# Modulation rows of a hybrid decoder block: fourteen of sixteen weight chunks summed on VectorE instead of TensorE

## The chip, the core and the metric

The kernel runs on one core of a Trainium2 chip. The metric is the device time of one execution in microseconds (us), as a median over runs. All tensors are float32. In the profile PE is TensorE (PEld its weight loads), DVE is VectorE, ACT is ScalarE, POOL is GpSimd, and SP is the engine that issues most transfers (SPq its queue).

## What is computed

A decoder block over 256 tokens of width 1024: six modulation vectors from a condition vector c, two token mixers side by side (a gated delta rule with four heads, and a gated linear recurrence), then a top-4-of-32 expert network, then a final norm. The part that the change touches is the first two lines; what it sits beside is the delta rule.

```python
c_act = jax.nn.silu(c)                       # (1, 1024)
mod = c_act @ w_ada[l] + b_ada[l]            # w_ada: (1024, 6144), so six rows of 1024
shift_m, scale_m, gate_m, shift_f, scale_f, gate_f = jnp.split(mod, 6, axis=-1)
h = rms_norm(x, norm_mix[l]) * (1.0 + scale_m) + shift_m
proj = h @ w_in[l]                           # all branches
...                                          # gated delta rule, RG-LRU, merge -> merged
x = x + gate_m * (merged @ w_out[l])
h = rms_norm(x, norm_ffn[l]) * (1.0 + scale_f) + shift_f
x = x + gate_f * moe_ffn(h, ...)             # 32 experts, 12.6 MB of weights each
```

Only shift_m and scale_m are needed at the start. The other four rows (gate_m, shift_f, scale_f, gate_f: the "second half") are needed after both mixers.

## The kernel before

**The stream of weights.** The list STREAM gives the order in which 1 MB chunks of the weights before the experts come into a ring of six slots: chunk n goes to slot n % 6, and SP waits for the release of chunk n - 6 (function release, L354) before it issues the load of n. SP takes them strictly in order. w_ada is cut into three parts of 2048 columns and eight chunks of 128 rows each, "ada" part k. Part 0 (shift_m, scale_m) comes first. The sixteen chunks of parts 1 and 2 come in pairs, one pair behind each of the last eight chunks of w_in (in12 to in19).

**A chunk on TensorE.** In ada (L469 to L482) the condition value of chunk k, repeated over 32 columns (c_bc), is the stationary operand, and the 128x2048 chunk is streamed in four pieces of 512 columns. Each piece goes to its own 32 partitions of one PSUM bank, and the eight chunks of a part accumulate there. The profile shows these matmuls at L477, eight records a chunk. After the eighth chunk, ada_rows on VectorE (L944, its instruction at L947) adds the bias and writes the rows to the tile mod in SBUF. After part 2, ScalarE's queue spreads the rows over partitions with 28 small transfers (rows_in), and SP waits for them before it loads the first expert.

**The level loop.** The delta rule needs the inverse of two triangular 128x128 matrices for each of four heads. It is built in levels 1 to 6 (the loop at L630 on TensorE, L1122 on VectorE, L1543 on ScalarE). A level on TensorE is X for both tiles, then PT and PU for both tiles (all at L510, function heads), then one projection chunk as filler (project(13 + level), L488), then one pair of ada chunks (L477). Beside it, ScalarE copies X out of PSUM (L1548) and takes the sigmoid of the projection (L1525), VectorE subtracts PT and PU from T and U (L1130, L1133), and GpSimd multiplies the masks for the next level (L1690, BM). TensorE's X of the next level waits for T and for the mask. In level 2 ada_rows(1) also runs on VectorE, in level 3 the scans of the recurrence (L1140) and a product (L1141). GpSimd and ScalarE prepare the scans' operands between the masks (L1699 to L1706, L1551).

**Before and behind the loop.** Two further pairs of ada chunks stand ahead of it: ada(1, (0, 1)) behind project(12), and ada(1, (2, 3)) behind project(13). Behind level 6 come vn0, S and kS with parts of in19 between them, then ada(2, (6,)) as filler while VectorE computes r from kS (L928, L1149), then vn1 and the outputs, then ada(2, (7,)). The branch products (L680), the output projection (L711), the router and the loop over the experts follow. The expert loop runs 34 items, of which 32 load weights (L418, 192 transfers of 2 MB in twelve slots).

Of the kernel before, what the change touches and what calls it, by code (L numbers as in the profile page):

```python
# [26 lines left out]
ALU = mybir.AluOpType  # L27
# [68 lines left out]
for _j in range(8):  # L96
    STREAM += [("in", IN_G + 256 * _j, 0)]
    STREAM += [("ada", 1 + (2 * _j) // KD, (2 * _j + a) % KD) for a in range(2)]
STREAM += [("branch", 256 * j, 0) for j in range(4)]
STREAM += [("out", 0, j) for j in range(4)]  # L100


# [57 lines left out]
def hybrid_block(nc, x, cond, w_ada, b_ada, norm_mix, norm_ffn, w_in, gdn_conv_w, gdn_a_log, gdn_dt_bias, gdn_norm_w,  # L160
# [3 lines left out]
    with ExitStack() as ctx:  # L164
# [70 lines left out]
        lru_a = view(lru_ws, 1024, (LT, SEQ))  # L235
        h2_flat = h2[:, :, :].rearrange("p t n -> p (t n)")
        lru_r, lru_i = view(h2_flat, 0, (LT, SEQ)), view(h2_flat, 1024, (LT, SEQ))

# [35 lines left out]
        def col(n, w=1):  # L274
# [35 lines left out]
        w_used = [sem(f"w_used{i}") for i in range(SLOTS // 2)]  # L310
        names = """const_in stage_in x_in bias_in bias_late masks_in ba_zero ba_in norm_in y_zero row_in gate_w_in
            router_in late_in b2_in b1_in o_read bias_ready bias_picked lin_ready dve_chain act_chain pool_chain sqrt_x xn_ready sig_c cb_ready ba_read sp_in sp_exp g_ready gbc_ready
# [41 lines left out]
        def release(n):  # L354

            kind, a, b = STREAM[n]
            if kind == "in":
                b, u = plan[f"in{[m for m in range(len(STREAM)) if STREAM[m][0] == 'in'].index(n)}"]
                return full[b], u + 1
            if kind == "branch":  # L360
                b, u = plan[f"bg{a // 256}"]
                return full[b], u + 1
            if kind == "ada" and b == KD - 1:
                b, u = plan[f"ada{a}"]
                return full[b], u + 1
            if kind == "out" and b == 3:
                b, u = plan["x11"]
                return full[b], u + 1
            before = [m for m in range(n + 1) if (STREAM[m][0] == "ada" and STREAM[m][2] < KD - 1)
                      or (STREAM[m][0] == "out" and STREAM[m][2] < 3)]  # L370
            return pre_used, len(before)
# [84 lines left out]
        def _(pe):  # L456
            position = [0]

            def next_chunk():
                n = position[0]  # L460
                position[0] += 1
                loads = sum(2 if STREAM[m][0] == "branch" else 1 for m in range(n % HALF, n + 1, HALF))
                pe.wait_ge(pre_loaded[n % HALF], 16 * loads)
                return ring[:, n % HALF, :]
# [4 lines left out]
            def ada(part, ks):  # L469

                name = f"ada{part}"
                for k in ks:
# [6 lines left out]
                    if k < KD - 1:  # L479
                        mm.then_inc(pre_used, 1)  # L480
                    else:
                        ended(mm, name)  # L482

            def project_part(n, w, part):
# [127 lines left out]
            project(12)  # L612
            ada(1, (0, 1))

# [8 lines left out]
            project(13)  # L623
            ada(1, (2, 3))
            for t in range(TT):
# [4 lines left out]
            for level in range(1, LEVELS):  # L630
# [4 lines left out]
                for t in range(TT):  # L635
                    wait_evac(pe, f"X{level}_{t}")
                    if level > 1:
                        wait_evac(pe, f"PU{level - 1}_{t}")
                    if level < LEVELS - 1:
                        heads(f"PT{level}_{t}", of(U, t), of(X, t))  # L640
                    heads(f"PU{level}_{t}", of(X, t), of(U, t))
                last_in = project(13 + level, range(4) if level < LEVELS - 1 else range(1))
                part, k = divmod(2 * (level + 1), KD)
                if level < LEVELS - 1:
                    ada(1 + part, (k, k + 1))

# [7 lines left out]
            wait_evac(pe, "S")  # L654
            heads("kS", of(knT, 1), of(state))
            ada(2, (KD - 2,))
            pe.wait_ge(S["r_ready"], 1)
# [262 lines left out]
        def _(v):  # L920
# [23 lines left out]
            def ada_rows(part):  # L944
# [3 lines left out]
                          f"ada{part}")  # L948

            ada_rows(0)  # L950
            wait_full(v, "modcol")
# [150 lines left out]
            for name, dst in (("knT1", knT[:, 1, :]), ("kbT1", kbT[:, 1, :]), ("qnT1", qnT[:, 1, :])):  # L1102
                wait_full(v, name)
                evacuated(v.tensor_copy(dst, bank_of(name)[:, :]), name)
            v.wait_ge(S["masks_in"], 16)

# [11 lines left out]
            for t in range(TT):  # L1118
                wait_full(v, f"qk{t}")
                evacuated(v.tensor_tensor(QKT[:, t, :], bank_of(f"qk{t}")[:, :], Dm[:, t, :], ALU.mult), f"qk{t}")  # L1120
            v.wait_ge(S["U0_ready"], TT)
            for level in range(1, LEVELS):  # L1122
                for t in range(TT):
# [9 lines left out]
                    evacuated(v.tensor_tensor(U[:, t, :], U[:, t, :], bank_of(name)[:, :], ALU.subtract), name)  # L1133
                if level == 2:
                    ada_rows(1)
                if level == 3:

# [3 lines left out]
                    v.tensor_tensor(xcT[:, :, :], xcT[:, :, :], ybT[:, :, :], ALU.mult).then_inc(S["lru_out"], 1)  # L1141
                    v.wait_ge(S["lru_out"], 1)


# [266 lines left out]
        def _(a):  # L1411
# [131 lines left out]
            for level in range(1, LEVELS):  # L1543
# [5 lines left out]
                if level == 2:  # L1549
                    a.wait_ge(S["lru_m"], 1)  # L1550
                    a.activation(xcT[:, :, :], xcT[:, :, :], ACT.Sqrt).then_inc(S["lru_sqrt"], 1)  # L1551
                if level < LEVELS - 1:
                    gate_sigmoid(13 + level)
# [176 lines left out]
```

## Time and profile before

| | before |
|---|---|
| median of 3 runs | 1290.08 us (1286.69 to 1291.59) |
| the profiled execution, its own time | 1288.24 us |
| its span, first to last instruction | 1286.4 us |
| mean granted TensorE clock | 0.996 |
| TensorE busy | 1198.5 us, 93% |
| VectorE busy | 434.8 us, 34% |
| ScalarE busy | 211.3 us, 16% |
| GpSimd busy | 41.4 us, 3% |
| L477, all 24 ada chunks | 192 matmul records, 26.4 us busy |

The profiled execution's own time is 1.84 us more than its span. Busy times of matmuls overlap, since they are pipelined, so what a group of matmuls costs is read from when the next group starts, which is what the chain of waits gives.

### The profile page before, as it was taken

How to read it: one execution, taken by the hardware profiler on the slowest of the kernel's cores; microseconds unless marked ns; L12 is line 12 of the kernel's file. 1: busy time of each engine (PE TensorE's matmuls, PEld its weight loads, DVE VectorE, ACT ScalarE, POOL GpSimd, SP SyncE). 2: the span in 40 equal slices, each digit the busy share in tenths (PEclk: the TensorE clock that was granted, in tenths of full speed). 3: DMA queues.
4: the chain of work that ended last, by engine and by line, in shares of the span. 5: the costliest groups of instructions: out<-in, count | busy, mean ns of one | idle time of the engine just before them, and what ended most of it. 6: DMA issues, size and time to landing. Idle time of an engine off the chain costs nothing.

```text
span 1286.4 us, 15242 instructions
## 1 busy us (share of the span) xinstructions
PE 1198.5 (93%) x5859; PEld 550.1 (43%) x5859; DVE 434.8 (34%) x893; ACT 211.3 (16%) x344; POOL 41.4 (3%) x32
## 2 busy tenths in 40 slices
PE   5999999999999999998899999998999999999986
PEld 2888888865333333333233333333333333333321
DVE  0574322335422433222234232233323223423223
ACT  1313421203111111111111111111111111111102
POOL 0001531000000000000000000000000000000000
PEclk9999999999999999999999999999999999999998
DMA  9944555697899999999959999999997899999994
GB/s 348 307 132 147 204 205 197 219 249 297 341 430 427 430 426 431 426 429 428 428 244 427 430 426 430 427 429 428 429 428 313 362 428 430 428 428 429 427 429 193
DMA packets 63688, 465.30 MB, mean 362 GB/s; under 512 B 7505, under 2 KB 32178, under 8 KB 36018
## 3 DMA queue, kind: packets, MB, share of 16 engines
q1 hardware_dynamic: 58448, 460.24, 87.0%
q10 hardware_dynamic: 5090, 4.49, 1.6%
q8 instruction: 16, 0.26, 0.1%
q0 software_dynamic: 128, 0.26, 0.1%
q14 instruction: 6, 0.05, 0.0%
HBM read 462.09 MB, written 1.05 MB: 360 GB/s over the span
## 4 chain that ended last, share of the span: by engine, by line
PE 63%; DMA 33%; ACT 2%; DVE 1%; issue 1%; SPq 0%; ACTq 0%; DVEq 0%
DMA ring<-in_w 31%; PE bank L814 24%; PE bank L488 11%; PE bank L895 10%; PE bank L510 3%; PE bank L865 3%; PE bank L778 2%; PE bank L680 2%; PE bank L711 2%; PE bank L785 2%; PE bank L477 2%; DMA ring<-in_w_ada 1%; ACT gatesT L1645 1%; PE bank L903 1%; PE bank L508 1%
## 5 line engine op out<-in xcount | busy, mean ns | idle before, releaser
L814 PE MATMUL bank<-ring,gatesT 128*64 128x512 f32 x2176 | 481.5, 595 | 27.3 <-DMA ring<-in_w 26.8
L814 PEld LDWEIGHTS bank<-ring,gatesT 128*64 128x64 f32 x2176 | 150.8, 137 | 331.3 <-issue 274.9
L895 PE MATMUL bank<-ring,gatesT 128*64 128x512 f32 x1088 | 242.4, 598 | 29.8 <-ACT gatesT L1645 29.8
L1350 DVE TENSOR_TENSOR ybT<-bank,modreg 128x512 f32<-128x512 f32 x68 | 43.8, 687 | 457.6 <-PE bank L814 457.6
L895 PEld LDWEIGHTS bank<-ring,gatesT 128*64 128x64 f32 x1088 | 77.9, 137 | 170.7 <-issue 170.7
L488 PE MATMUL bank<-hT,ring 128*128 128x256 f32 x640 | 140.8, 379 | 0.0
L488 PEld LDWEIGHTS bank<-hT,ring 128*128 128x128 f32 x640 | 120.4, 190 | 16.2 <-issue 0.4
L1640 ACT ACTIVATE gatesT<-gatesT 128x512 f32<-128x512 f32 x34 | 21.4, 631 | 506.6 <-DVE gatesT L1354 506.6
L1340 DVE TENSOR_TENSOR x_sb<-x_sb,bank 128x512 f32<-128x512 f32 x136 | 84.3, 682 | 3.1
L1366 DVE TENSOR_TENSOR gatesT<-bank,area 128x512 f32<-128x512 f32 x34 | 23.5, 692 | 179.4 <-PE bank L895 179.4
L865 PE MATMUL bank<-gatesT 64*128 64x512 f32 x280 | 69.6, 615 | 0.6 <-ACT gatesT L1650 0.6
L778 PE MATMUL bank<-h,gatesT 128*64 128x512 f32 x272 | 64.2, 592 | 0.1
L1650 ACT ACTIVATE gatesT<-bank 128x256 f32<-128x256 f32 x34 | 13.1, 384 | 248.2 <-PE bank L903 248.2
L1373 DVE STREAM_TRANSPOSE modreg<-xcT 128x512 f32<-128x512 f32 x68 | 44.4, 691 | 1.2
L865 PEld LDWEIGHTS bank<-gatesT 64*128 64x128 f32 x280 | 24.2, 186 | 44.8 <-issue 44.0
L1640 ACT ACT_TABLE_LOAD x33 | 42.3, 1283 | 1.6 <-issue 1.0
L778 PEld LDWEIGHTS bank<-h,gatesT 128*64 128x64 f32 x272 | 19.5, 137 | 38.6 <-issue 38.2
L510 PEld LDWEIGHTS bank<-area 128*128 128x128 f32 x272 | 31.2, 192 | 4.7 <-issue 4.2
L510 PE MATMUL bank<-area 128*128 128x128 f32 x272 | 32.3, 279 | 0.2 <-ACT area L1542 0.2
L477 PE MATMUL bank<-ring,small 128*32 128x512 f32 x192 | 26.4, 652 | 6.5 <-DVE small L937 4.3
L1645 ACT ACTIVATE gatesT<-bank 128x512 f32<-128x512 f32 x34 | 20.3, 597 | 64.1 <-PE bank L785 64.1
L785 PEld LDWEIGHTS bank<-cst,hT 128*128 128x128 f32 x136 | 19.0, 209 | 25.6 <-ACT hT L1643 25.0
(279 smaller groups left out, 701.5 us busy)
## 6 DMA issues: line engine op xcount, KB each, us to landing
ring<-in_w SPq DMA_DIRECT2D x192, 2048.0 KB, 19.9
ring<-in_w_ada SPq DMA_DIRECT2D x24, 1024.0 KB, 8.5
ring<-in_w_in SPq DMA_DIRECT2D x20, 1024.0 KB, 5.5
ring<-in_w_out SPq DMA_DIRECT2D x4, 1024.0 KB, 12.3
ring<-in_w_branch_gdn SPq DMA_DIRECT2D x4, 512.0 KB, 4.8
ring<-in_w_branch_lru SPq DMA_DIRECT2D x4, 512.0 KB, 5.9
area<-modreg ACTq DMA_DIRECT2D x28, 64.0 KB, 6.9
x_sb<-in_x SPq DMA_DIRECT2D x2, 512.0 KB, 5.4
```

Of the source, the lines that this page charges most:

```text
L477: mm = pe.matmul(bank_of(name)[32 * q:32 * q + 32, :], c_bc[:, k, :], w[:, 512 * q:512 * q + 512], start=k == 0, stop=k == KD - 1)
L488: mm = pe.matmul(bank_of(f"in{n}")[:, 256 * half:256 * half + 256], w[:, k, 128 * half:128 * half + 128], hT[:, k, :], start=k == 0, stop= ...
L510: mm = pe.matmul(bank_of(name)[:, s], lhsT(h), rhs(h), start=True, stop=True)
L778: mm = pe.matmul(bank[b][64 * half:64 * half + 64, :], sel[:, t, :], h2[:, t, 512 * half:512 * half + 512], start=t == 0, stop=t == TT - 1)
L785: mm = pe.transpose(bank[b][:, P * j:P * j + P], columns[j], ident)
L814: mm = pe.matmul(bank[bU[half]][64 * group:64 * group + 64, :], hsel[:, k % 4, C64 * (k // 4):C64 * (k // 4) + C64], w[:, at:at + 512], st ...
L865: mm = pe.matmul(bank[b][:, :], sgT[rows, P * t:P * t + P], y_sb[rows, :], start=True, stop=True)
L895: mm = pe.matmul(bank[bY][64 * group:64 * group + 64, :], actT[:, k % 4, 64 * (k // 4):64 * (k // 4) + 64], w[:, kk, 512 * group:512 * gro ...
L1340: ins = v.tensor_tensor(xs, xs, bank[bO[2 * t + half]][:, :], ALU.add)
L1350: ins = v.tensor_tensor(yb_flat[:, 512 * half:512 * half + 512], bank[bU[half]][:, :], bias_now[:, half, :], ALU.add)
L1373: ins = v.transpose(bias_now[:, half, :].rearrange("p (b f) -> p b f", f=32), b1_now[:, 16 * half:16 * half + 16, :].to_broadcast([P, 16, ...
L1640: a.activation(sig, glu, ACT.Sigmoid, scale=SW_ALPHA).then_inc(S["sig_ready"], 1)
```

## The change

For fourteen of the sixteen chunks (all of part 1, and 0 to 5 of part 2) TensorE does nothing any more. VectorE multiplies the whole 128x2048 chunk by the condition value of each partition and adds it to an accumulator of 128x2048 in SBUF (one instruction a chunk, the first of each part without the addition). Part 1's accumulator lies in the upper half of gatesT, part 2's in h2. When all chunks of a part are in, four matmuls with a stationary block of ones (32 columns) sum the accumulator over its partitions into the same bank as before. For part 1 that is the whole result; part 2 gets its chunks 6 and 7 on TensorE as before, on top of the sum. A summed chunk is released by the semaphore ada_taken, which also orders VectorE's accumulations.

The takes stand on VectorE behind the last evacuation of each stage: (1; 0, 1) before the stage of kk, (1; 2, 3) before level 1, (1; 4, 5) and (1; 6, 7) behind levels 1 and 2, (2; 0, 1), (2; 2, 3) and (2; 4, 5) behind levels 3, 4 and 5. ada_rows(1) moves from level 2 to level 3, ahead of the scans. ScalarE waits for ada1 before the sigmoid that overwrites the accumulator.

```diff
+SUMMED = 2 * KD - 2
+def summed(part, k):
+    return part > 0 and KD * (part - 1) + k < SUMMED
...
+            if kind == "ada" and summed(a, b):
+                return S["ada_taken"], KD * (a - 1) + b + 1
...
+            def ada_sum(part, value, stop):
+                pe.wait_ge(S["ada_taken"], value)
+                open_bank(pe, f"ada{part}")
+                for q in range(4):
+                    mm = pe.matmul(bank_of(f"ada{part}")[32 * q:32 * q + 32, :], ones[:, 0:32],
+                                   ada_acc[part - 1][:, 512 * q:512 * q + 512], start=True, stop=stop)
+                if stop:
+                    ended(mm, f"ada{part}")
...
             project(12)
-            ada(1, (0, 1))
...
             project(13)
-            ada(1, (2, 3))
...
+                if level == 3:
+                    ada_sum(1, KD, True)
                 last_in = project(13 + level, range(4) if level < LEVELS - 1 else range(1))
-                part, k = divmod(2 * (level + 1), KD)
-                if level < LEVELS - 1:
-                    ada(1 + part, (k, k + 1))
...
             heads("kS", of(knT, 1), of(state))
+            ada_sum(2, SUMMED, False)
             ada(2, (KD - 2,))
...
+            def ada_take(part, ks):
+                acc = ada_acc[part - 1]
+                for k in ks:
+                    n = STREAM.index(("ada", part, k))
+                    v.wait_ge(pre_loaded[n % HALF], 16 * len(range(n % HALF, n + 1, HALF)))
+                    w, c = ring[:, n % HALF, :], sil[:, k:k + 1]
+                    if k == 0:
+                        ins = v.tensor_scalar(acc, w, c, None, ALU.mult)
+                    else:
+                        v.wait_ge(S["ada_taken"], KD * (part - 1) + k)
+                        ins = v.scalar_tensor_tensor(acc, w, c, acc, ALU.mult, ALU.add)
+                    ins.then_inc(S["ada_taken"], 1)
...
+            ada_take(1, (0, 1))
             v.wait_ge(S["masks_in"], 16)
...
             v.wait_ge(S["U0_ready"], TT)
+            ada_take(1, (2, 3))
...
-                if level == 2:
+                if level < 3:
+                    ada_take(1, (2 * level + 2, 2 * level + 3))
+                if level == 3:
                     ada_rows(1)
-                if level == 3:
...
+                if 3 <= level < LEVELS - 1:
+                    ada_take(2, (2 * level - 6, 2 * level - 5))
...
+                if level == 3:
+                    wait_full(a, "ada1")
                 if level < LEVELS - 1:
                     gate_sigmoid(13 + level)
```

## Rows read from the trace of the kernel before

**Rows 1.** Page, part 2: busy tenths in 40 slices of the span, 32 us each.

```profile
PE   5999999999999999998899999998999999999986
PEclk9999999999999999999999999999999999999998
DMA  9944555697899999999959999999997899999994
```

**Rows 2.** Windows, 160 to 200: us; busy PE, PEld, DVE, ACT, POOL; clock; DMA; GB/s.

```profile
160.00:200.00 40.00, 40.00 (x263) 32.37 (x262) 11.47 (x16) 8.24 (x11) 11.69 (x8) 1.00 0.52 190
```

**Rows 3.** Chain of waits, 139 to 248: start us, us, what.

```profile
139.58 1.85 PE bank L477 x16
...
184.06 5.62 PE bank L510 x48
189.68 6.91 PE bank L488 x32
196.59 1.85 PE bank L477 x16
...
225.34 1.85 PE bank L477 x16
...
246.08 0.99 PE bank L477 x8
```

**Rows 4.** Timeline behind kS: start us, us, engine, line, operation [idle before <-releaser].

```profile
238.81 1.07 PE L477 MATMUL bank<-ring,small 128*32 128x512 f32 x8
238.92 0.69 DVE L928 TENSOR_TENSOR ring<-bank,small 128x512 f32<-128x512 f32 x1 [7.10 <-PE bank L510]
...
240.39 2.05 PE L510 MATMUL bank<-ring,area 128*128 128x128 f32 x16 [0.51 <-DVE ring L1149]
```

**Rows 5.** Lines by form, VectorE to 330 us: xcount, busy us, mean ns.

```profile
L928 DVE TENSOR_TENSOR ring<-ring,small 128x512 f32<-128x512 f32 x8 | 5.1, 687 | 0.1
...
L942 DVE TENSOR_SCALAR h<-x_sb,small 128x1024 f32<-128x1024 f32 x2 | 1.4, 750 | 0.0
...
L1183 DVE SCALAR_TENSOR_TENSOR area<-area 128x1024 f32<-128x1024 f32 x1 | 1.2, 1226 | 0.5 <-DMA area<-modreg 0.5
```

**Rows 6.** Timeline, VectorE, end of level 3 and start of level 4.

```profile
189.72 0.69 DVE L1133 TENSOR_TENSOR area<-area,bank 128x512 f32<-128x512 f32 x1
190.32 2.86 DVE L1140 TENSOR_TENSOR_SCAN xcT<-lru_ws,h 128x256 f32<-128x256 f32 x4
193.22 1.22 DVE L1141 TENSOR_TENSOR xcT<-xcT,ybT 128x1024 f32<-128x1024 f32 x1
201.58 0.69 DVE L1130 TENSOR_TENSOR area<-area,bank 128x512 f32<-128x512 f32 x1 [7.14 <-PE bank L510]
```

**Rows 7.** Timeline, GpSimd and VectorE where they overlap, and GpSimd's masks of one level.

```profile
143.47 1.53 POOL L1690 TENSOR_TENSOR area<-area,cst 128x512 f32<-128x512 f32 x1 [7.74 <-DVE area L1109]
...
144.08 1.47 DVE L1114 TENSOR_TENSOR area<-cst,area 128x512 f32<-128x512 f32 x1
```

**Rows 8.** Timeline, GpSimd alone: the longest preparation of the scans, masks for level 3.

```profile
161.10 3.64 POOL L1703 TENSOR_SCALAR xcT<-xcT 128x1024 f32<-128x1024 f32 x1
170.86 2.15 POOL L1690 TENSOR_TENSOR area<-area,cst 128x512 f32<-128x512 f32 x2 [6.12 <-PE bank L510]
```

**Rows 9.** Line L394, 90 to 240: landing of the sixteen ada loads.

```profile
DMA to landing us min/median/max: 4.7/6.9/9.6
```

**Rows 10.** Window 320 to 325, columns as in rows 2.

```profile
320.00:325.00 5.00, 4.22 (x23) 1.43 (x24) 2.44 (x12) 0.52 (x2) 0.00 (x0) 1.00 0.01 3
```

**Rows 11.** Waits of SP's queue, 240 to 480: us in total, times, longest us.

```profile
SPq L430 <- DMA area<-modreg: 15.3, 1, 15.3
```

**Rows 12.** Chain of waits, 460 to 660: the first wait for expert weights and its period.

```profile
472.16 23.89 DMA ring<-in_w
...
529.30 25.49 DMA ring<-in_w
...
554.84 3.68 PE bank L814 x16
```

More of the change, by code:

```diff
@@ L236, in hybrid_block @@
         h2_flat = h2[:, :, :].rearrange("p t n -> p (t n)")
+        ada_acc = (gatesT[:, KD:2 * KD, :].rearrange("p t n -> p (t n)"), h2_flat)
         lru_r, lru_i = view(h2_flat, 0, (LT, SEQ)), view(h2_flat, 1024, (LT, SEQ))
@@ L310, in hybrid_block @@
         w_used = [sem(f"w_used{i}") for i in range(SLOTS // 2)]
-        names = """const_in stage_in x_in bias_in bias_late masks_in ba_zero ba_in norm_in y_zero row_in gate_w_in
+        names = """const_in stage_in ada_taken x_in bias_in bias_late masks_in ba_zero ba_in norm_in y_zero row_in gate_w_in
             router_in late_in b2_in b1_in o_read bias_ready bias_picked lin_ready dve_chain act_chain pool_chain sqrt_x xn_ready sig_c cb_ready ba_read sp_in sp_exp g_ready gbc_ready
@@ L368, in release @@
                 return full[b], u + 1
-            before = [m for m in range(n + 1) if (STREAM[m][0] == "ada" and STREAM[m][2] < KD - 1)
+            before = [m for m in range(n + 1) if (STREAM[m][0] == "ada" and STREAM[m][2] < KD - 1
+                                                  and not summed(*STREAM[m][1:]))
                       or (STREAM[m][0] == "out" and STREAM[m][2] < 3)]
@@ L459, in next_chunk @@
             def next_chunk():
+                while STREAM[position[0]][0] == "ada" and summed(*STREAM[position[0]][1:]):
+                    position[0] += 1
                 n = position[0]
```

## The prediction

> **What bounds the kernel now.** I read the slices of the page first, for where each engine is busy, then the chain of waits, then the timeline of the stretch that the diff touches. The slices show three things [rows 1]: TensorE at 9 tenths or more in every slice but the first and a few, its clock at full speed (9 tenths or more granted, the 2.4 GHz level) in all but the last digit, and the transfers at 4 to 7 tenths in slices 2 to 7, where the change lies, and at 9 from slice 10 on. The window from 160 to 200 us says it sharply: TensorE 40.00 of 40 us, VectorE 11.47, ScalarE 8.24, GpSimd 11.69, transfers half busy [rows 2]. The chain of waits through the level loop is TensorE alone: 5.62 us for X, PT and PU, 6.91 us for the projection, 1.85 us for the pair of ada chunks, and again [rows 3]. So a level takes 14.38 us, and every us of TensorE's that goes there is a us off the path, as long as what it hid stays hidden.
>
> In the expert loop the bound changes. The first wait for expert weights in the chain stands at 472 us; from there a step is 25.5 us of transfer and 3.68 us of matmuls and waits of a few hundredths, 29.4 us an expert [rows 12]. A gain ahead of the loop survives this only if the stream of expert weights also starts earlier. That is a step of its own, below.
>
> **What TensorE loses.** Seven pairs of chunks go: behind in12, behind in13, and in levels 1 to 5. The chain has all seven as pieces of 1.85 us (the first at 139.58, the last at 225.34; two of them and the one in level 3 are shown) [rows 3]. 7 x 1.85 = 12.95 us. The busy time at L477 (26.4 us for 24 chunks on the page) is no measure of this, since the four pieces of a chunk overlap in the array; the next start is.
>
> **What TensorE gains.** Two groups of four matmuls, each 128 rows by 32 columns against 512, the very shape of one ada chunk. A lone chunk costs 0.99 us (246.08) [rows 3]. ada_sum(1) stands alone between PU of level 3 and project(16): 0.99 us, all on the path. ada_sum(2) stands ahead of ada(2, (6,)), and there TensorE waits anyway: ada(2, (6,)) starts at 238.81, VectorE needs until 240.34 for r, and TensorE sits idle for 0.51 us before vn1 at 240.39 [rows 4]. With the sum ahead of the chunk the two are a pair, 1.85 us, from about 238.90 to 240.75; vn1 then starts 0.36 us later than before instead of 0.99. If the two do not run as tightly as a pair it is 0.99 - 0.51 = 0.48. I take 0.36. The wait for ada_taken costs TensorE nothing there if the last take (level 5) is over, which it is by more than 10 us. Sum: 12.95 - 0.99 - 0.36 = 11.60 us less on TensorE. Bounds from the rows: 11.5 and 12.0 (both sums hidden in part, at 0.46 each).
>
> **What VectorE gains, and what covers it.** The trace has no instruction of 128x2048. Of the same kind it has a scalar_tensor_tensor of 128x1024 from SBUF at 1226 ns and two-input instructions of 128x512 at 687 ns [rows 5]. That is 1226 - 687 = 539 ns for 512 columns, so 1226 + 2 x 539 = 2.30 us for 2048. The first take of a part has one tensor input; the tensor_scalar of 128x1024 took 750 ns [rows 5], so 1.3 to 1.5 us for 2048, and certainly no more than 2.30. Twelve at 2.30 and two at 1.4 make 30.4 us, in pairs of 4.6 us (3.7 where a part begins), and with some hundredths between two for the semaphore 4.7 us.
>
> In a level VectorE has four evacuations of 0.69 us, 2.8 us, and so 7.5 us with a pair, in a level that will take 5.62 + 6.91 = 12.53 us. What matters is where the pair stands: behind the last evacuation. TensorE's next need of VectorE is T for X of the next level, and that evacuation lies ahead of the pair. The first instruction that queues behind the pair is the evacuation of PT of the next level. The narrowest place is level 3. There the last evacuation ended at 190.41, the scans and the product (2.86 and 1.22 us) ended at 194.44, and PT of level 4 was ready at 201.58 [rows 6]. Afterwards the last evacuation of level 3 ends 4 x 1.85 = 7.40 us earlier, at 183.0; ada_rows(1) waits for ada_sum(1) and ends at about 184.0; scans and product end at 188.1; the pair (2; 0, 1) ends at 191.9. PT of level 4 is ready 5 x 1.85 - 0.99 = 8.26 us earlier, at 193.3. So 1.4 us are free in the narrowest place and 5 us in the others. And being late there does not yet cost: TensorE needs that T only at X of the next level, behind another projection of 6.91 us. Cover for the takes: that projection. If it were gone, each pair would stand on the path with up to 4.7 us.
>
> **The loads.** Each chunk is released by VectorE instead of TensorE, and SP takes the releases in order, so a late take holds up the w_in chunk behind it. The loads of ada chunks land in 4.7 to 9.6 us [rows 9], and each is asked for two stages, 25 us, ahead of its use. The load of level 3's pair is issued when level 1's takes are done, at about 163 us (166 if they are held up), has landed by 176, and is used at 188; the other pairs are alike. What comes nearer is the need: the takes stand ahead of the projection, where TensorE's matmuls stood behind it. No load becomes a wait, by at least 5 us.
>
> **GpSimd.** Its masks and its preparation of the scans read SBUF too. Where both engines worked, VectorE's L1114 at 144.08 took 1.47 us instead of 0.69, and GpSimd's mask 1.53 us instead of half of 2.15 [rows 5, 7, 8]. So each pair of takes and GpSimd's work delay one another, up to their whole length. The Trainium skill, SBUF — State Buffer, section SBUF: two separate sides, says the same in a stronger form, and against this change: a VectorE instruction with two SBUF inputs and a GpSimd one that reads SBUF exclude each other for the whole instruction. The trace agrees: the 0.78 us more on L1114 is about what was left of the mask. From the rows: the masks of a level start when its X is ready, five us ahead of the takes, and end after 2.15 us, so only the preparation of the scans collides (the long one of 3.64 us at 161.10 [rows 8], and three others). Let every one of them wait for a whole pair: the preparation is then over at about 168.8, the first half of mask 3 (behind it in GpSimd's queue) at 169.9, the second waits for the pair (1; 6, 7), 170.5 to 175.1, and is ready at 176.2; X of level 3 wants it at 184.0 - 7.4 = 176.6 us. It just holds. I count 0, and 1 us as the upper bound.
>
> **Does the gain pass through the expert loop?** The first loads wait for rows_in, whose 28 transfers start from ada_rows(2), which lies behind the loop and moves with it (SP waited 15.3 us for it [rows 11]). They fill free slots; then the transfers stand still at 0.01 busy from 320 to 325 us, waiting for TensorE to free a slot [rows 10]. The unbroken stream begins with TensorE's release at 324.35. All of these are events that move with TensorE, so the stream starts 11.6 us earlier, and so does the end.
>
> **Sum.** 1288.24 - 11.60 = 1276.64 us for the profiled execution. It was 1.84 us faster than the median of 1290.08; from the median it would be 1278.48. I give the middle, 1277.6 us.
>
> **Rivals.**
> 1. Part of the gain is given back in waits inside the levels: a collision with GpSimd that holds a mask beyond its 0.5 us of slack in level 3, or pieces that do not follow one another as tightly when the pair between them is gone. 2 to 5 us back: 1279 to 1283. For it: the narrow slack of mask 3. Against: the chain passes from projection straight to other work elsewhere without a gap. Chance 0.07.
> 2. The change does nothing, because the expert stream does not start earlier: 1288 to 1290. For it: a third of the span hangs on transfers. Against: the transfers are idle just before the stream begins [rows 10]. Chance 0.04.
> 3. Slower: GpSimd's masks, excluded by pairs of takes, become the bound of the levels. The mask of level 3 started at 170.86, was ready at 173.0 [rows 8], and X of level 3 started at 184.0 [rows 3]: 11 us to spare, 9 with the shorter level. A pair of takes of length P that holds it up costs P - 9 us in each of levels 2 to 6, so the change turns slower where 5 x (P - 9) exceeds 11.6, from P = 11.3 us, against my 4.7. At three times my estimate, P = 14, it is 25 - 11.6 = 13 us more, 1302 us. The Trainium skill's page named above is the rule by which a mask would wait out the whole pair. For it: 1.47 against 0.69 us on L1114 [rows 5, 7]. Against: only the take itself would have to be 5.6 us, and 1226 ns for half its columns speaks for 2.3 [rows 5]. Chance 0.03.
>
> **Numbers.** The forecast (gain 11 to 12 us) has chance 0.86, rival 1 0.07, rival 2 0.04, rival 3 0.03. The range: 12.0 us below the lowest run of before (1286.69) is 1274.7; above, 11.5 below the highest run (1291.59) is 1280.1, and rival 1 reaches to 1282.5 with a chance that I want in. So 1274.5 to 1282.5. About 0.5%, 6.45 us, is what a measurement of this kernel can tell from no change. Faster by more than that: the forecast and most of rival 1, 0.91. Within: 0.06. Slower: 0.03.
>
> **What would show it.** Right: the level period in the chain at 12.5 us instead of 14.4; no piece of L477 between 139 and 246 but two; takes of 2.3 us on VectorE with idle time between the last take and the next PT; vn1 waiting on TensorE itself and no longer on VectorE; the first expert release at about 312.8. Wrong: idle time of TensorE ahead of X named after GpSimd or VectorE, takes of 4 us or more, takes waiting for ring<-in_w_ada, or the standstill of transfers ahead of the stream gone. The prediction would also be wrong if TensorE's granted clock fell in the shortened loop, for which no row speaks, as TensorE stays without idle time.

## The result, and the profile after

| | before | changed |
|---|---|---|
| median of the runs | 1288.71 us (now four runs) | 1274.97 us (1273.9 to 1277.25) |
| ratio, 95% interval | | 0.9887 (0.9872 to 0.9901) |
| profiled execution, its own time | 1288.24 us | 1277.25 us |
| its span | 1286.4 us | 1275.4 us |
| VectorE busy | 434.8 us | 469.7 us |

The change is faster by 1.1%, 13.7 us between the medians, where 11.6 us were forecast. Two later sets of runs of the same kernel gave 10.5 us (0.9914, 0.9900 to 0.9927) and 13.9 us (0.9896, 0.9881 to 0.9912). The mean of the three ratios, 0.9899, is 13.0 us.

The page's slices after, against [rows 1]:

```profile
PE   5999999998999998989999999989999999999986
DVE  0574765345243322222342322333232223333223
PEclk9999999999999999999999999999999999999998
DMA  9944557777999999999959999999996999999994
```

The same window as [rows 2], 160 to 200 us:

```profile
160.00:200.00 40.00, 40.00 (x258) 36.37 (x257) 28.89 (x25) 9.00 (x12) 11.80 (x8) 1.00 0.65 237
```

TensorE is still busy all the time, with 1.00 of its clock granted; VectorE went from 11.47 to 28.89 us. The chain of waits, with the group behind project(12) and then levels 1 to 3 (start us, us, what), against [rows 3]:

```profile
138.84 3.57 PE bank L531 x32
...
156.18 6.91 PE bank L509 x32
163.09 5.42 PE bank L531 x48
168.50 6.91 PE bank L509 x32
175.41 5.42 PE bank L531 x48
180.83 0.99 PE bank L500 x8
181.82 7.10 PE bank L509 x32
```

The pair is gone, as expected. But from level 2 on the piece for X, PT and PU is 5.42 us, and was 5.62; and the projection behind the sum is 7.10 us, where all others are 6.91. Both lie next to a group of 32-column matmuls in the one kernel and not in the other. That difference is what the sum on record missed. From the starts of TensorE's groups in the two timelines:

| from start to start | before | changed | less |
|---|---|---|---|
| project(12) to project(13) | 12.53 | 10.49 | 2.04 |
| project(13) to X of level 1 | 10.20 | 8.24 | 1.96 |
| X of level 1 to level 2 | 14.38 | 12.43 | 1.95 |
| level 2 to 3 | 14.37 | 12.33 | 2.04 |
| level 3 to 4 (sum of part 1 in it) | 14.38 | 13.51 | 0.87 |
| level 4 to 5 | 14.38 | 12.33 | 2.05 |
| level 5 to 6 | 14.37 | 12.32 | 2.05 |
| level 6 to ada(2, (7,)) | 18.89 | 19.06 | -0.17 |
| sum | 113.50 | 100.71 | 12.79 |

What each pair took with it is 1.95 to 2.05 us by these intervals, not 1.85. The two smallest stand around level 1, whose X waits for ScalarE in both kernels (0.25 and 0.30 us of idle time), and the pair behind project(13) leaves no lengthened piece behind it.

### The profile page after: what moved, and what is told of

It is laid out like the page before. It is cut to its first block, busy times and chain, and to the rows that moved or that the text cites. A ratio compares the mean times of both kernels' runs of the same rounds, so it can differ in the third digit from the quotient of the medians.

```text
span 1275.4 us, 15077 instructions
## 1 busy us (share of the span) xinstructions
PE 1186.8 (93%) x5763; PEld 547.4 (43%) x5763; DVE 469.7 (37%) x907; ACT 211.1 (17%) x344; POOL 46.8 (4%) x32
## 4 chain that ended last, share of the span: by engine, by line
PE 61%; DMA 35%; ACT 2%; DVE 1%; issue 1%; ACTq 1%; SPq 0%; DVEq 0%
DMA ring<-in_w 34%; PE bank L833 23%; PE bank L509 11%; PE bank L914 10%; PE bank L531 3%; PE bank L884 2%; PE bank L797 2%; PE bank L699 2%; PE bank L730 2%; PE bank L804 2%; DMA ring<-in_w_ada 1%; ACT gatesT L1685 1%; PE bank L488 1%; PE bank L922 0%; PE bank L529 0%
## 5 line engine op out<-in xcount | busy, mean ns | idle before, releaser
L914 PE MATMUL bank<-ring,gatesT 128*64 128x512 f32 x1088 | 242.7, 599 | 29.8 <-ACT gatesT L1685 29.8
L914 PEld LDWEIGHTS bank<-ring,gatesT 128*64 128x64 f32 x1088 | 78.1, 137 | 170.9 <-issue 170.9
L730 PE MATMUL bank<-ring,hT 128*128 128x512 f32 x64 | 28.3, 596 | 0.0
## 6 DMA issues: line engine op xcount, KB each, us to landing
ring<-in_w_out SPq DMA_DIRECT2D x4, 1024.0 KB, 12.8
```

The costliest lines, as they stand in the source:

```text
L730: mm = pe.matmul(bank_of(name)[:, :], mergedT[:, k, P * t:P * t + P], w_out_sb[k // 2][:, k % 2, 512 * half:512 * half + 512], start=k == ...
L914: mm = pe.matmul(bank[bY][64 * group:64 * group + 64, :], actT[:, k % 4, 64 * (k // 4):64 * (k // 4) + 64], w[:, kk, 512 * group:512 * gro ...
```

## The experiments

Beside the time there is a finer yardstick. The time of a run scatters by 3 to 5 us, so for parts of a us the text takes the distance on TensorE from the start of project(12) to the start of the output projection (L711, in the changed kernel L730): 143.10 us before, 130.31 us changed. It came out at 143.11 in the second profile of the kernel before, and at 130.49 and 130.31 in two more of the changed one, so it repeats within 0.2 us.

**A. The handover behind narrow matmuls.** The theory, formed from the table above (H): behind matmuls of fewer than 128 stationary columns the first weight load of the next group is not hidden. The rival (R): a group costs what its piece in the chain shows.

```diff
+            def probe(cols):
+                open_bank(pe, "ada1")
+                pe.matmul(bank_of("ada1")[0:cols, :], ones[:, 0:cols], cst[:, C_LEVEL:C_LEVEL + 512], start=True, stop=True)
...
             project(12)
+            pe.wait_ge(S["masks_in"], 16)
+            probe(64)
...
                 last_in = project(13 + level, ...)
+                if level == 1:
+                    probe(32)
+                if level == 2:
+                    probe(P)
```

> The changed kernel with three single matmuls of 512 columns added on TensorE, whose result nobody uses: with a stationary block of 64 columns behind project(12), of 32 columns behind project(14) in level 1, of 128 columns behind project(15) in level 2. Theory H (handover): behind matmuls of fewer than 128 stationary columns the first weight load of the next group is not hidden, about 0.2 us in the following group, which the sum on record did not count. Then X of level 2 starts about 0.2 us later behind the 32-column matmul than its own pieces in the chain say, the following group at L531 has 5.62 us where it had 5.42, and behind the 128-column matmul it keeps 5.42. Theory R (the sum on record: a group costs what its own piece in the chain shows): 5.42 us in both. The 64-column matmul tells whether the width or the narrowness of 32 is it: 3.77 us for the kk and qk group where it had 3.57, or 3.57.

The chain of waits of this kernel (its L508 is the added matmul, L536 the heads):

```profile
139.72 1.00 PE bank L508 x2
140.72 3.77 PE bank L536 x32
...
165.17 0.98 PE bank L508 x2
166.14 5.61 PE bank L536 x48
...
178.67 0.86 PE bank L508 x2
179.52 5.42 PE bank L536 x48
```

The timeline of the weight loads in it, behind 32 columns and behind 128:

```profile
166.07 5.49 PEld L536 LDWEIGHTS bank<-area 128*128 128x128 f32 x48 [0.84 <-issue]
...
178.93 0.19 PEld L536 LDWEIGHTS bank<-area 128*128 128x128 f32 x1 [0.24 <-issue]
```

Behind 64 and 32 columns the next group is 0.20 and 0.19 us longer, behind 128 columns it is not. The loads show it: behind 128 columns the next load runs at 178.93, while the matmul that ends at about 179.5 still streams; behind 32 columns it begins at 166.07, together with the first matmul of its group. The narrow matmul is also longer itself, 0.98 to 1.00 us against 0.86 for the same 512 columns. So one narrow matmul costs 1.17 us, and since four side by side (0.99 us at L500) cost no more than one (0.98), a group of four costs 1.18. The whole yardstick confirms the prices: 1.20 + 1.17 + 0.86 = 3.23 us for the three added matmuls, and it is 133.54 us here against 130.31. H holds, R falls. Why the load waits behind a narrow matmul is not shown. The Trainium skill, TensorE: Matmul & The Clock Gate, section Part 3: Packing small matmuls, says that matmuls in different tiles of the array run concurrently at some ns apart; the trace agrees, 0.99 against 0.98 us.

**B. Half of the change.** Part 1 alone goes to VectorE.

```diff
-SUMMED = 2 * KD - 2
+SUMMED = KD
...
+                if 3 <= level < LEVELS - 1:
+                    ada(2, (2 * level - 6, 2 * level - 5))
...
-            ada_sum(2, SUMMED, False)
...
-                if 3 <= level < LEVELS - 1:
-                    ada_take(2, (2 * level - 6, 2 * level - 5))
```

> Half of the change: only part 1 (eight chunks, four pairs) goes to VectorE, with one sum in level 3; part 2 stays on TensorE in its pairs. From the start of project(12) to the output projection the kernel before has 143.10 us, the changed one 130.31 to 130.49. Theory H: three pairs at 1.85 + 0.2, the pair behind in13 at 1.86 (there T waits for ScalarE), less 0.99 + 0.19 for the sum: 6.83 us off, 136.3 us. Theory R, the sum on record with the pieces of the chain alone: 4 x 1.85 - 0.99 = 6.41 us off, 136.7 us. Time about 6.5 to 7 us below the kernel before.

Measured: 136.18 us, 6.92 less than before; H said 6.83 and R 6.41. The median fell from 1290.54 to 1282.64 us (ratio 0.995, 0.9932 to 0.9968), 7.9 us where 6.5 to 7 were expected; runs that scatter by 3 us do not tell these apart.

**C. Do the takes cost anything?** Twelve takes cut to 64 columns.

```diff
                     w, c = ring[:, n % HALF, :], sil[:, k:k + 1]
+                    if k > 0:
+                        acc, w = ada_acc[part - 1][:, 0:64], w[:, 0:64]
```

> The changed kernel with twelve of the fourteen takes cut to 64 columns (the first of each part stays whole), so VectorE does almost none of the added work; the rest of the accumulation is left out. Theory C (covered, as on record): TensorE's starts in the level loop stay within 0.1 us of the changed kernel's, the period of a level stays 12.33 us and the time is the same within 0.3%. Rival (the takes delay something by contention with GpSimd or by loads): the levels get shorter, the first X stage starts earlier than 150.49 us less the run's own offset, and 1 us or more is gained.

TensorE needs 130.31 us here, as with the full takes (130.31 to 130.49): the takes are covered whole. The twelve take 7.8 us here where they took 32.6, so what was removed is most of the added work and not all of it. The time of this kernel (1300.46 us) says nothing of it, and the expectation of the same time failed: the modulation rows are wrong without the accumulation, and the expert loop runs 35 items instead of 34 (32 matmuls at L914 an item, 1120 against 1088 on the page). That the router deals the tokens out otherwise with other rows is the likely reason; it was not looked at.

```profile
L914 PE MATMUL bank<-ring,gatesT 128*64 128x512 f32 x1120 | 248.0, 595 | 30.6 <-ACT gatesT L1687 30.6
```

How long the takes are in the changed kernel, and what is free behind them, by its own rows (lines by form on VectorE, then the timelines of VectorE and GpSimd):

```profile
L980 DVE SCALAR_TENSOR_TENSOR gatesT<-ring,small,gatesT 128x2048 f32<-128x2048 f32 x7 | 20.9, 2988 | 0.4
L980 DVE SCALAR_TENSOR_TENSOR h<-ring,small,h 128x2048 f32<-128x2048 f32 x5 | 11.7, 2349 | 0.3
```

```profile
133.87 4.25 DVE L980 SCALAR_TENSOR_TENSOR gatesT<-ring,small,gatesT 128x2048 f32<-128x2048 f32 x1
...
153.54 0.69 DVE L1165 TENSOR_TENSOR area<-area,bank 128x512 f32<-128x512 f32 x1 [1.01 <-PE bank L531]
...
191.76 0.69 DVE L1165 TENSOR_TENSOR area<-area,bank 128x512 f32<-128x512 f32 x1 [1.37 <-PE bank L531]
```

```profile
132.62 3.35 POOL L1736 TENSOR_TENSOR h<-h,xcT 128x1024 f32<-128x1024 f32 x1
...
156.93 5.74 POOL L1743 TENSOR_SCALAR xcT<-xcT 128x1024 f32<-128x1024 f32 x1
...
164.07 2.14 POOL L1730 TENSOR_TENSOR area<-area,cst 128x512 f32<-128x512 f32 x2 [1.40 <-PE bank L531]
```

A take is 2.35 us where GpSimd hardly works (the five of part 2) and 2.99 us in the mean of part 1's, 4.25 us for the worst; GpSimd's long instruction went from 3.64 to 5.74 us [rows 8]. The exclusion that the Trainium skill, SBUF — State Buffer, section SBUF: two separate sides, describes is there on both sides (4.25 us for 2.35 at 133.87, beside 3.35 for 2.36 on GpSimd), and costs nothing: TensorE waits for neither engine between 125 and 240 us. No take waits for a load either. The 1.4 us that the prediction left in level 3 are 1.37 us at 191.76; the narrowest place is ahead of PT of level 1, 1.01 us at 153.54, where the pair before it is stretched.

**D. Where would it begin to cost?** Each two-input take done two and three times.

```diff
+                        for again in range(2):   # range(1) in the other
+                            step(v.scalar_tensor_tensor(acc, w, cst[:, C_STRICT:C_STRICT + 1], acc, ALU.mult, ALU.add))
                         ins = v.scalar_tensor_tensor(acc, w, c, acc, ALU.mult, ALU.add)
```

> The changed kernel with each of the twelve two-input takes done three times (twice with a column of zeros as factor), so a pair in a level takes 14.1 us instead of 4.7. The prediction's third rival put the point where the change turns slower than the kernel before at 11.3 us a pair and gave 1302 us at 14. Theory D (VectorE is the bound of the level once its own work is longer than TensorE's): 2.8 + 14.3 = 17.1 us a level instead of 12.33, in levels 1, 2, 4, 5; level 3 has 0.7 + 4.1 us more and two takes of which one is a single one, 2.8 + 4.8 + 1.3 + 7.1 = 16 us; with the waits ahead of T and level 1, some 20 to 24 us more than the changed kernel, 1295 to 1300 us. Rival (GpSimd's masks, excluded by takes, set the pace): TensorE waits at X are named after GpSimd and the time is above 1302 us. Rival (slack is larger than thought, since the evacuation of PT has a projection of room): under 1290 us.

> The changed kernel with each two-input take done twice (once with a column of zeros as factor): 9.5 us a pair. In the kernel with takes three times as long VectorE set the pace of the levels, 20 us each, because its own work of 2.8 us and the takes, stretched by GpSimd, exceeded TensorE's 12.3. Theory D (VectorE costs nothing until its work in a level is longer than TensorE's 12.33 us): here it is 2.8 + 9.5 = 12.3 us plus 1 us of stretch in levels 1 and 2, and in level 3 2.8 + 4.8 + 1.3 + 4.7 = 13.6 us against 13.5, so it is at the edge: 0 to 3 us slower than the changed kernel, TensorE's clock nearly full. Rival (each us of VectorE's work costs some of the path): twelve takes of 2.35 us more, 28 us, and a third of it in the time, 9 us slower.

Three times: 1320.23 us, ratio 1.0235 (1.0220 to 1.0251), 172.51 us on TensorE's yardstick. Its timeline on TensorE (level 2's X) and its window 160 to 200:

```profile
169.88 7.85 PE L531 MATMUL bank<-area 128*128 128x128 f32 x48 [6.63 <-DVE area L1167]
...
207.35 1.93 PE L500 MATMUL bank<-gatesT,cst 128*32 128x512 f32 x8 [9.41 <-DVE gatesT L982]
```

```profile
160.00:200.00 40.00, 26.08 (x144) 23.97 (x142) 39.61 (x20) 7.21 (x9) 25.74 (x7) 0.83 0.46 155
```

The waits ahead of X are named after VectorE, not GpSimd, and VectorE is busy for 39.61 of 40 us. But theory D has the levels wrong: from X to X they take 19.2 and 20.0 us in levels 1 and 2, 27.8 in level 3 (with the wait of 9.41 us for the sum), and 12.3 in levels 4 and 5, where the projection behind PU still covers VectorE's lag; it is paid behind level 6, with a wait of 10.73 us for PU. The pair behind level 1 is 17.5 us instead of 14.1, stretched by GpSimd, which itself is busy for 25.74 us. So the yardstick is 42.2 us longer than in the changed kernel and not 20 to 24, and the time is 1320 us and not 1295 to 1300. The rival (masks set the pace) had a time above 1302 us right and the mechanism wrong. TensorE's granted clock fell as well, to 0.83 in this window, where it was busy for 26.08 us; no expectation had that.

Twice: 1284.6 us, ratio 0.996 (0.995 to 0.997), yardstick 138.45 us, 8.1 more than the changed kernel. I expected 0 to 3. The timeline of TensorE in level 3, and windows over its wait and what follows:

```profile
187.33 1.93 PE L500 MATMUL bank<-gatesT,cst 128*32 128x512 f32 x8 [5.84 <-DVE gatesT L982]
189.19 8.53 PE L509 MATMUL bank<-hT,ring 128*128 128x256 f32 x32
```

```profile
176.00:188.00 12.00, 6.16 (x53) 5.49 (x55) 11.83 (x7) 1.79 (x3) 5.96 (x3) 0.88 0.67 245
...
187.30:189.20 1.90, 1.87 (x9) 0.21 (x9) 1.90 (x4) 0.00 (x0) 0.00 (x0) 0.50 0.48 91
189.20:193.00 3.80, 3.80 (x15) 3.16 (x12) 3.70 (x6) 0.00 (x0) 0.00 (x0) 0.64 0.58 235
193.00:197.60 4.60, 4.60 (x23) 4.03 (x22) 4.43 (x4) 0.00 (x0) 0.00 (x0) 1.00 0.00 0
```

The whole loss stands here. It is the wait of ada_sum(1) for its eighth chunk, 5.84 us, and behind it the sum and the projection are slow, 1.93 and 8.53 us for 1.07 and 7.17. The granted clock shows why: behind the wait it is 0.50, the 1.2 GHz level, for the whole sum, 0.64 in the first part of the projection and 1.00 again from 193 us on. TensorE's X did not wait for VectorE in levels 2 and 3. So the nearest deadline of the takes is the sum, not the evacuation of PT. In the changed kernel the eighth take ended at 174.92 and the sum began at 180.76: 5.8 us to spare. Where between 4.7 and 9.5 us a pair the cost begins was not tried. On a straight line between the two runs (5.4 us faster than the kernel before at a nominal 9.5 us a pair, 31 us slower at 14.1) the change turns slower at about 10 us a pair, an estimate; the prediction said 11.3.

**E. What a sum costs in either place.** ada_sum(2) moved ahead of the last projection chunk.

```diff
+                if level == LEVELS - 1:
+                    wait_evac(pe, "ada1")
+                    ada_sum(2, SUMMED, False)
                 last_in = project(13 + level, ...)
...
-            ada_sum(2, SUMMED, False)
             ada(2, (KD - 2,))
```

> The changed kernel with ada_sum(2) moved ahead of the last projection chunk in level 6, from its place ahead of ada(2, (6,)). Theory F (behind kS it fills TensorE's wait for r and costs 0.27 us, elsewhere it costs its whole 0.99 us and 0.19 us in the group behind it): TensorE starts ada(2, (7,)) 0.9 us later than in the changed kernel, counted from the start of project(12) in each (100.7 us there), and the 0.5 us wait ahead of vn1 is back. Rival (the sum costs the same in both places): 100.7 us again.

TensorE started ada(2, (7,)) 101.63 us behind project(12), 0.92 us later, and the wait ahead of vn1 is back:

```profile
228.64 2.05 PE L531 MATMUL bank<-ring,area 128*128 128x128 f32 x16 [0.52 <-DVE ring L1189]
```

In the changed kernel, by the timeline of TensorE behind kS, against [rows 4]:

```profile
225.00 1.07 PE L500 MATMUL bank<-h,cst 128*32 128x512 f32 x8
225.88 1.04 PE L488 MATMUL bank<-ring,small 128*32 128x512 f32 x8
226.85 2.05 PE L531 MATMUL bank<-ring,area 128*128 128x128 f32 x16
```

From the first narrow group to vn1: 1.58 us before, 1.85 after. The second sum costs 0.27 us there, elsewhere 1.18.

**F. Further along the same way.** All sixteen chunks on VectorE (three takes each in levels 4 and 5); and, on top of that, both sums behind kS, with both ada_rows behind r on VectorE and no wait for ada1 on ScalarE.

```diff
-SUMMED = 2 * KD - 2
+SUMMED = 2 * KD
...
-            ada_sum(2, SUMMED, False)
-            ada(2, (KD - 2,))
+            ada_sum(2, SUMMED, True)
...
-            ada(2, (KD - 1,))
...
-                    ada_take(2, (2 * level - 6, 2 * level - 5))
+                    ada_take(2, ((0, 1), (2, 3, 4), (5, 6, 7))[level - 3])
```

```diff
-    order += [("ada2", 1)]
+    order += [("ada2", 2)]
...
-        ada_acc = (gatesT[:, KD:2 * KD, :].rearrange("p t n -> p (t n)"), h2_flat)
+        ada_acc = (spare[:, 512 * 6:512 * 10], h2_flat)
...
-                if level == 3:
-                    ada_sum(1, KD, True)
...
+            ada_sum(1, KD, True)
             ada_sum(2, SUMMED, True)
```

> All sixteen chunks on VectorE: levels 4 and 5 take three chunks each instead of two, ada(2, (6,)) and ada(2, (7,)) are gone from TensorE. By theory H (a narrow group costs its own 0.99 us and 0.2 us in the next) and F: ada(2, (7,)) gives 1.19 us, and behind kS only ada_sum(2) is left, 0.99 us inside the 1.58 us that VectorE needs anyway, which gives 0.27. TensorE reaches the output projection 1.4 us earlier than in the changed kernel, 129.1 us behind the start of project(12) instead of 130.3 to 130.4, and the time falls by 1.4 us, at the edge of what five rounds tell. Rival (the transposes of o then wait for VectorE, as the chunk had covered that): 0.3 us only is gained. Rival (VectorE is late with PU of level 6, three takes of 7.1 us stand before it): vn0 waits and nothing is gained.

> As the kernel with all sixteen chunks on VectorE, and the sum over partitions of part 1 too is moved from level 3 to behind kS, beside that of part 2 (its accumulator lies where kn and kb have been read, its result goes to bank 1 and part 2's to bank 2). By theories H and F level 3 loses 1.18 us, and the two sums behind kS take 1.85 us where 1.58 are waited for anyway, 0.27 us. TensorE reaches the output projection 0.9 us earlier than with all sixteen chunks alone, 2.3 us earlier than the changed kernel, and the time falls by 2.3 us against the changed kernel. Rival: the rows reach the output projection too late or VectorE's two additions of the bias delay the reduction of o; then less than 1 us is left of it.

> The version with all sixteen chunks on VectorE and both sums behind kS, once more and beside the changed kernel. TensorE reaches the output projection 2.2 to 2.4 us earlier than in the changed kernel. If all of that reaches the end, its median is 2 to 2.5 us below that of the changed kernel on the same chip; if the loop's own spread hides it, within 1 us.

The yardstick is 129.03 us with all sixteen, 1.28 less than the changed kernel, and 128.11 and 128.12 with both sums behind kS, 2.2 less. In the latter the two sums run as one piece where TensorE waited anyway (chain of waits, second run):

```profile
224.30 1.85 PE bank L500 x16
226.15 1.98 PE bank L531 x16
```

The medians: 1277.76 us with all sixteen (before 1289.99; ratio 0.9906, 0.9889 to 0.9922); 1274.22 (0.9889, 0.9872 to 0.9906) and 1275.06 us with both sums, the last beside 1276.67 for the changed kernel on one chip. The intervals of all these ratios overlap those of the changed kernel. The gain on TensorE is certain, in the time it is 1.6 us by one pair of medians and not proven.

**G. Does the gain reach the end?** Two repeats of the changed kernel and a second profile of the kernel before.

> The changed kernel once more, as it is. Three readings so far: TensorE reaches the expert loop 13.05 us earlier, the profiled execution ends 11.0 us earlier, and the median of the runs is 13.7 us lower. Theory V (the stretch behind the expert loop's start varies from one execution to the next): the median stays 13 to 15 us below that of the kernel before, and this second profile has another distance from the first expert release to the end than 964.1 us (962.05 in the kernel before), nearer 961 to 963. Theory L (the expert loop really lost 2 us, the stream being less well fed): the distance is 964 us again and the median difference shrinks to 11 to 12 us.

> The kernel before, as it is, for a second profile. From TensorE's first expert matmul to the end of the first stretch that the transfers bound, the first profile has 322.55 us; the changed kernel has 324.55 and 324.18, and five of the experiments have 322.8 to 324.9. If this stretch varies by itself (theory V), it is anywhere in 322 to 325 us here and the span 1285 to 1290. If the earlier start of the loop costs 1.6 to 2 us of the gain (theory L), it is 322.5 again.

> The changed kernel once more, beside the version with both sums behind kS, on one chip. Its medians so far lay 13.7 and 10.5 us below the kernel before, while TensorE reaches the output projection 12.6 to 12.8 us earlier in both profiles. Theory V: 10 to 14 us below again, about 12.8 in the mean of the three.

| | first expert matmul | end of span | between |
|---|---|---|---|
| before, first and second profile | 320.35, 320.24 | 1286.4, 1287.9 | 966.05, 967.66 |
| changed, three profiles | 307.31, 308.25, 307.82 | 1275.4, 1274.6, 1274.8 | 968.09, 966.35, 966.98 |

The expert loop is as long in one kernel as in the other, within 2 us by which both vary of themselves (968.09 is the profile that ended only 11.0 us earlier). About 0.3 us of TensorE's gain is lost ahead of it: from the start of the output projection to that matmul it is 44.74 and 44.75 us before and 45.24, 45.13 and 45.05 us changed, with a wait of 0.45 us for VectorE (L1241) that the kernel before does not have, nor the one with both sums behind kS (44.75 us); what brings it was not tried. The step to the stream of weights is right too. In the changed kernel the transfers stand still from 305 to 310 us, as from 320 to 325 in [rows 10], and SP's first load behind the standstill is at 311.30 us, where it was 324.35 (the window, then the timelines of SP in the changed kernel and in the kernel before):

```profile
305.00:310.00 5.00, 3.68 (x20) 1.73 (x22) 1.92 (x11) 1.02 (x2) 0.00 (x0) 1.00 0.03 10
...
311.30 4.92 SPq L427 DMA_DIRECT2D ring<-in_w  x2
...
324.35 4.93 SPq L418 DMA_DIRECT2D ring<-in_w  x2
```

As expectations these three were half right. In the second set the distance from the first expert release to the end was 962.35 us, as theory V had it, while the median of 10.5 us fitted neither V nor, quite, L. The second profile of the kernel before has 323.68 us up to the end of the first stretch of transfers, where L wanted 322.5 again, and the third set gave 13.9 us. Both speak for V, and the mean gain in the time (13.0 us) is no less than the 12.5 us by which TensorE reaches the loop earlier in the mean of the profiles; with two and three profiles a loss of under 1 us in the loop is not excluded. What makes the loop longer or shorter by 2 us from one execution to the next was not tried.

## Why the prediction came out as it did

The direction and most of the mechanism were right: TensorE was the bound of the stretch, the takes hide, the gain passes through the expert loop, and no take waits for a load. The step that failed is the price of what TensorE loses. The size was too small, 11.6 us against 12.8 us on TensorE and 13.0 us in the mean of the ratios, and the forecast of 1277.6 us stands 2.6 us above the median measured, 1274.97 us, which is only 0.5 us above the lower edge of the range.

- **What TensorE loses: the term that failed.** "7 x 1.85 = 12.95 us". The chain's piece at L477 ends where the next matmul starts, and the weight load that this one had to wait out is booked to the following piece. The 5.62 us ahead of the projection, in the very same [rows 3], held 0.20 us of it; a level without the pair shows it, as do the weight loads' own rows (0.84 us of idle time behind a narrow matmul against 0.24). The prediction took the piece for the whole price. Measured: 14.14 us for the seven (the table's first seven rows with the sum's 1.18 put back), 1.2 us more: 0.20 us behind six of the pairs, and nothing behind the one in front of level 1, where ScalarE is waited for. By the same slip the level was forecast at 12.53 us (5.62 + 6.91), and is 12.33.
- **The two sums.** ada_sum(1) 0.99 on record, 1.18 measured, with the handover. ada_sum(2) 0.36 on record, 0.27 at its place, and 0.17 in the table's last row, since a tenth of a us of level 5's handover falls into it. In the table they are 1.35 us together, as on record, by two errors that cancel.
- **The takes.** 2.30 us on record, 2.35 measured without GpSimd. Beside it one took 4.25 us, and takes of 4 us or more were named as a sign of being wrong: they came, and cost nothing. The narrowest place ahead of a PT is level 1 with 1.01 us, not level 3 with 1.37. And of the takes' deadlines, the one that costs first when they grow is the sum of part 1, which the prediction did not weigh as a deadline; with 5.8 us to spare this did not matter.
- **GpSimd.** "It just holds" was far too narrow: the masks for level 3 were ready at 166.21, and X of level 3 ran at 175.25, 9 us later. The prediction let each of GpSimd's instructions wait for a whole pair. In the trace the takes stretched two of them by 1.9 and 2.1 us (from 2.79 and 3.64), one by 1.0 (from 2.36), and the other three not at all, so none lost more than one take's length, and the masks for level 3 did not start late. That nothing was lost here is as forecast; the narrow margin was not there.
- **Rival 3.** The change turns slower at a pair of about 10 us, an estimate, where 11.3 were on record, and by VectorE's own time and the lower clock, not by GpSimd's masks; at 14 us it is 1320 us and not 1302. That 10 lies near 11.3 is luck.
- **The stream.** The first expert release came at 311.30 us, where about 312.8 was forecast: the 1.2 us above, and a start of project(12) that was 0.75 us earlier in this profile (131.76 against 132.51 us), less 0.5 us ahead of the loop.
- **The slices.** That the transfers are "at 9 from slice 10 on" reads [rows 1] too smoothly: single slices have 5, 7 and 8 tenths. Nothing in the sum hung on it.
- **The starting level.** The forecast started from 1289.2 us, between the profiled execution and the median then known; the later medians of the kernel before are 1288.7 to 1290.5, so this is no part of the miss. Of the 2.6 us, 1.2 are the mis-sized term; the other 1.4 are within the 3 to 5 us by which runs scatter, and two later medians of the changed kernel (1276.67 and 1278.47) lie on either side of the forecast.

## What to carry to other kernels

Price an operation in a dense stretch of TensorE by the period of the loop with and without it, or count the idle time of the weight loads that follow it, and not only its own piece in the chain; a group of matmuls narrower than 128 columns costs 0.2 us beyond itself here, unless the next group waits for another engine anyway. Put such groups together, and where TensorE waits for another engine anyway, as behind kS. An engine with 70% idle time can take work for nothing, but ask first for its nearest deadline, which can be the new consumer (here the sum) and not the old ones.

## What the runs showed of the hardware that was not expected

- The first 128-column weight load behind matmuls of 32 or 64 stationary columns does not overlap them: the next group is 0.19 to 0.20 us longer; and a single narrow matmul over 512 columns takes 0.98 to 1.00 us where a full one takes 0.86.
- A wait of TensorE of 5.84 us was followed by a sum of 1.93 us for 1.07, with 0.50 of the clock granted, and by a projection of 8.53 us for 7.17, with 0.64 in its first 3.8 us; the price of VectorE being late is thus more than the wait, 8.1 us for 5.84.
- VectorE's 128x2048 instruction with two SBUF inputs went from 2.35 to as much as 4.25 us beside GpSimd, and GpSimd's 128x1024 instruction from 3.64 to 5.74.
